# Constants in separate transfers, adaLN woven with the first h, x of later groups fetched ahead into another room, and the denominators' sum placed ahead of a product

## What was changed

It has four parts.

- cin, x, the bias table and the other constants get semaphores of their own. cin is transferred first, then the first piece of x and its halo, then the small constants and the rest of x. The bias table and tile 1's x are issued after the eighth adaLN slice has been multiplied, and the two exponentials of constants move to a step `tables` behind the first group's keys and values. The table's staging room moves to the second 8 chunks of `bigB`, for which tile 1's ninth gate waits.
- The first eight adaLN slices stand in pairs between the steps that form the first h; each quarter of the modulation has its own event.
- The x of tiles 2 to 5 is transferred twice: once into `mixed1`, as soon as the last product of w_ff2 of the tile before has been made (the norm ahead of layer 1 reads it there), and once into `xA`/`xB` as before, for the residual sum.
- On VectorE the sum of a block's denominators and the sink (`dd`) stands ahead of the next block's first product of exponentials and bias table (`pr`). TensorE's order is not affected by this part.

```diff
--- before.py
+++ after.py
@@ -163,13 +163,16 @@
         u = [[] for _ in range(8 if cur else 4)]
         if cur:
             u[0] += [("sc",) + cur + (0,)]
+            if prv:
+                u[1] += [("dd",) + prv]
             u[1] += [("pr",) + cur + (0,)]
             u[2] += [("sc",) + cur + (1,)]
             u[3] += [("pr",) + cur + (1,)]
             u[4] += [("sc",) + cur + (2,)]
             u[5] += [("pr",) + cur + (2,)]
         if prv:
-            u[1 if cur else 0] += [("dd",) + prv]
+            if not cur:
+                u[0] += [("dd",) + prv]
             u[2 if cur else 1] += [("rd",) + prv]
             u[4 if cur else 3] += [("oo",) + prv]
         f += u
@@ -210,9 +213,9 @@
         if c:
             S += [("ssq", "pre1", 0, 0, c - 1)]
     S += [("ssq", "pre1", 0, 0, 7), ("rstd", "pre1", 0, 0)]
-    S += [("ada", 0, s) for s in (4, 5, 6, 7, 0, 1, 2, 3)]
     for i in range(5):
         if i < 4:
+            S += [("ada", 0, 4 + i), ("ada", 0, i)]
             S += [("xr", "pre1", 0, 0, 2 * i), ("xr", "pre1", 0, 0, 2 * i + 1)]
         if i:
             S += [("hh", "pre1", 0, 0, 2 * i - 2), ("hh", "pre1", 0, 0, 2 * i - 1)]
@@ -241,6 +244,8 @@
             S += seg
             S += weave(kvq(B) + gates(B, 0), [[("diag", g, l, i)] for i in range(4)], [3, 6, 9, 12])
             S += [("save", g, l)]
+            if (g, l) == (0, 0):
+                S += [("tables",)]
             mods = (later if l == 0 else later1) if g == 0 else []
             S += weave(alternate(gates(A, 1), gates(B, 1), 2), mods[:4], range(3, 4 * len(mods[:4]), 4))
             convA = [[("conv", A, l, m)] for m in range(8)]
@@ -477,7 +482,7 @@
     ustl = sb("ustl", [128, NCH, 32], F32)
     kout, vout, scst = rD[:, 0:256], rD[:, 256:512], rD[:, 512:768]
     cstage = expS[:, 0, 0:136]
-    bstage = big[1][:].rearrange("p c t -> p (c t)")[:, 0:4096].bitcast(F32)
+    bstage = big[1][:].rearrange("p c t -> p (c t)")[:, 8 * TW:8 * TW + 4096].bitcast(F32)
     pall = es.enter_context(nc.psum_tensor("pall", [128, 4096], F32))
 
     def bank(i):
@@ -491,7 +496,9 @@
     v_evac, v_u, v_norm, v_hb, v_prob, v_rd, v_mlp, v_set, v_kv = (signal(n) for n in ("v_evac", "v_u", "v_norm", "v_hb", "v_prob", "v_rd", "v_mlp", "v_set", "v_kv"))
     w_here = [signal("w_here%d" % i, 16) for i in range(NW)]
     x_here = [[signal("x_here%d_%d" % (i, j), 16) for j in range(4)] for i in range(2)]
+    x_ahead = [[signal("x_ahead%d_%d" % (i, j), 16) for j in range(4)] for i in range(2)]
     xh_here = signal("xh_here", 16)
+    bias_here, cin_here = signal("bias_here", 16), signal("cin_here", 16)
     c_here, id_here, sc_here = signal("c_here", 16), signal("id_here", 16), signal("sc_here", 16)
     y_out = [signal("y_out%d" % i, 16) for i in range(2)]
     kv_out, cv_out, cache_out = signal("kv_out", 16), signal("cv_out", 16), signal("cache_out", 16)
@@ -510,6 +517,10 @@
     def sq_view(key, lo):
         g = Geo(key[1], key[2])
         return sqb[g.S][:, plan.sq[key] % NSQ, g.off + lo:g.W]
+
+    def x_of(which, t, l):
+
+        return mixed1[t % 2] if which == "pre1" and l == 0 and t >= 2 else xT[t % 2]
 
     def lo_of(which, t, l):
         g = Geo(t, l)
@@ -824,6 +835,8 @@
             elif kind == "q":
                 a_evac.done(copy(big[g.S][:, 24 + s[3], g.lo:TW], mid, scale=0.125), (s,))
             elif kind == "gate":
+                if (t, l, s[3]) == (1, 0, 8):
+                    act.wait_ge(a_set, "E")
                 a_evac.done(e.activation(out=big[g.S][:, s[3], g.lo:TW], in_=mid, func=AF.Sigmoid), (s,))
             elif kind == "cg":
                 m = s[3]
@@ -854,7 +867,7 @@
             a_sq.done(e.activation(out=sq_view(key, g.lo), in_=bank(b)[:, g.off + g.lo:g.W], func=AF.Square), key)
             if kind == "ff2" and l == 0 and t >= 2:
                 act.wait_ge(y_out[g.S], t - 2)
-            act.wait_ge(v_set, "der", l, kg)
+            act.wait_ge(v_set, "der", l, kg, m // 2)
             a_evac.done(e.activation(out=dst[g.S][:, m, g.lo:g.P], in_=bank(b)[:, g.off + g.lo:g.off + g.P], func=AF.Identity,
                                      scale=der[:, l, kg, m, 0:1]), (s[:4],))
 
@@ -867,7 +880,7 @@
                 act.wait_ge(ps_full, ("ssq",) + prior)
             lo = lo_of(which, t, l)
             if which == "pre1" and l == 0:
-                act.wait_ge(x_here[g.S][c // 2], t)
+                act.wait_ge((x_ahead if t >= 2 else x_here)[g.S][c // 2], t)
             elif which == "pre1":
                 act.wait_ge(v_norm, "x", "post2", t, 0, c // 2)
             else:
@@ -877,7 +890,7 @@
                 a_sq.done(e.activation(out=sqb[0][:, plan.sq[key] % NSQ, 0:128], in_=xh[:, c, :], func=AF.Square))
                 a_sq.done(e.activation(out=sq_view(key, 0), in_=xT[0][:, c, :], func=AF.Square), key)
             else:
-                a_sq.done(e.activation(out=sq_view(key, lo), in_=xT[g.S][:, c, lo:TW], func=AF.Square), key)
+                a_sq.done(e.activation(out=sq_view(key, lo), in_=x_of(which, t, l)[:, c, lo:TW], func=AF.Square), key)
 
         def rms(s):
             _, which, t, l = s
@@ -905,8 +918,8 @@
             ka, kb = (0, 1) if which == "pre1" else (3, 4)
             lo = lo_of(which, t, l)
             act.wait_ge(v_norm, "xr", which, t, l, c)
-            act.wait_ge(v_set, "der", l, ka)
-            act.wait_ge(v_set, "der", l, kb)
+            act.wait_ge(v_set, "der", l, ka, c // 2)
+            act.wait_ge(v_set, "der", l, kb, c // 2)
             prev = before(t, l)
             if which == "pre2":
                 act.wait_ge(ps_full, ("bg", t, l, 7))
@@ -935,9 +948,12 @@
         for s in steps:
             kind = s[0]
             if kind == "start":
+                act.wait_ge(cin_here, "c")
+                a_set.done(e.activation(out=scT[:].rearrange("p c n -> p (c n)"), in_=cstage, func=AF.Silu), ("scT",))
+            elif kind == "tables":
                 act.wait_ge(c_here, "all")
-                a_set.done(e.activation(out=scT[:].rearrange("p c n -> p (c n)"), in_=cstage, func=AF.Silu), ("scT",))
                 a_set.done(e.activation(out=es_t[:], in_=es_t[:], func=AF.Exp), ("es",))
+                act.wait_ge(bias_here, "bias")
                 a_set.done(e.activation(out=E[:].rearrange("p a h i -> p (a h i)"), in_=bstage, func=AF.Exp), ("E",))
             elif kind in ("k", "v", "q", "gate", "cg", "bg", "ff1"):
                 evac(s)
@@ -993,7 +1009,7 @@
             dst = der[:, l, k, m0:m0 + 2, :]
             dve.wait_ge(ps_full, s)
             dve.wait_ge(c_here, "all")
-            names = [("der", l, k)] if sl % 4 == 3 else []
+            names = [("der", l, k, sl % 4)]
             if gofs is None:
                 v_set.done(tt(dst, pv, bb, ALU.add), (s,), *names)
                 return
@@ -1139,6 +1155,8 @@
             dve.wait_ge(a_evac, (kind, t, l, c + 1))
             if g.last:
                 dve.wait_ge(v_evac, (kind, t, l, c + 1))
+            if which == "post1" and l == 0:
+                dve.wait_ge(x_here[g.S][i], t)
             rv = rstd[g.S][:, g.off + g.lo:g.W].unsqueeze(1).to_broadcast([128, 2, TW - g.lo])
             mv, xv = src[g.S][:, c:c + 2, g.lo:TW], xT[g.S][:, c:c + 2, g.lo:TW]
             v_norm.done(tt(mv, mv, rv, ALU.mult), ("m", which, t, l, i))
@@ -1158,13 +1176,14 @@
                 if Geo(p[1], p[2]).last:
                     dve.wait_ge(v_hb, *p)
             if which == "pre1":
-                dve.wait_ge(x_here[g.S][c // 2], t)
+                if l == 0:
+                    dve.wait_ge((x_ahead if t >= 2 else x_here)[g.S][c // 2], t)
             tv = tmp[:, tmp_of[s[1:]], :]
             if lo < 0:
                 v_norm.done(tt(tv[:, 0:128], xh[:, c, :], rstd[0][:, 0:128], ALU.mult))
                 v_norm.done(tt(tv[:, 128:512], xT[0][:, c, :], rstd[0][:, 128:512], ALU.mult), ("xr",) + s[1:])
             else:
-                v_norm.done(tt(tv[:, g.off + lo:g.W], xT[g.S][:, c, lo:TW], rstd[g.S][:, g.off + lo:g.W], ALU.mult), ("xr",) + s[1:])
+                v_norm.done(tt(tv[:, g.off + lo:g.W], x_of(which, t, l)[:, c, lo:TW], rstd[g.S][:, g.off + lo:g.W], ALU.mult), ("xr",) + s[1:])
 
         def normed_sample(s):
             _, which, t, l, c = s
@@ -1228,9 +1247,9 @@
                 v_set.done(e.memset(epsc[:], EPS), ("eps",))
             elif kind == "ada":
                 ada(s)
-                if s == ("ada", 0, 3):
-                    dve.wait_ge(a_set, "E")
-                    v_set.done(tt(Esn[:], E[:, 1], bdm.unsqueeze(1).to_broadcast([128, 16, 64]), ALU.mult), ("Esn",))
+            elif kind == "tables":
+                dve.wait_ge(a_set, "E")
+                v_set.done(tt(Esn[:], E[:, 1], bdm.unsqueeze(1).to_broadcast([128, 16, 64]), ALU.mult), ("Esn",))
             elif kind == "xc":
                 cx(s)
             elif kind == "uhead":
@@ -1286,21 +1305,33 @@
```

(26 more changed lines are left out.)

## The computation

```python
def trunk_layer(x, c, ...):                      # two layers, one after the other
    mod = silu(c) @ w_ada + b_ada                # adaLN: sh1, sc1, ga1, sh2, sc2, ga2
    h = rms_norm(x, g_pre1) * (1 + sc1) + sh1
    b_g, c_g, xc, q, k, v, gates = split(h @ w_in)
    y_conv = (b_g * short_conv(c_g * xc)) @ w_br_conv
    # window attention of 128, softmax with a sink in the denominator, and a bias by distance
    y_attn = attention(q, k, v, rel_table, sinks) @ w_br_attn
    g_conv, g_attn = split(sigmoid(gates))
    mixed = (g_conv * y_conv + g_attn * y_attn) @ w_o
    x = x + ga1 * rms_norm(mixed, g_post1)
    h2 = rms_norm(x, g_pre2) * (1 + sc2) + sh2
    ff = square(relu(h2 @ w_ff1)) @ w_ff2
    return x + ga2 * rms_norm(ff, g_post2)
```

## Where the time went without the edit

| | |
|---|---|
| three timed runs | 2592.95, 2627.28 and 2881.11 us |
| the profiled execution, its own time | 2591.1 us |
| its span on the slowest core (core 1) | 2589.6 us |
| TensorE (PE) busy | 2390.7 us, 92% of the span |
| ScalarE (ACT), VectorE (DVE), GpSimd (POOL) busy | 1049.1, 903.7, 246.8 us |
| chain that ended last | PE 80%, DVE 6%, issue 5%, DMA 5%, ACT 4% |
| mean granted clock of TensorE, by core | 0.990 to 0.993 |
| in the first 70 us: `bigB<-bias` | 1024 KB, 36.1 us to landing |
| `xA<-xin`, four pieces | 384 KB each, 24.8 us to landing (median) |
| `xB<-xin`, four pieces | 384 KB each, 43.3 us to landing (median) |
| `wslot<-w_ada` and `wslot<-w_in`, 18 slices | 512 KB each, 21.9 and 20.0 us to landing (median) |

### Its profile

The page is one execution under the profiler, slowest core; times in us unless marked ns, Lnnn a source line. Parts: engine busy times, 40 slices in busy tenths (PEclk is TensorE's granted clock), DMA queues, the critical chain, the costliest instruction groups (busy, mean ns, idle before and its releaser), DMA issues.

```text
span 2589.6 us, 43270 instructions; the slowest of 8 cores (2580.4 to 2589.6 us)
## 1 busy us (share of the span) xinstructions
PE 2390.7 (92%) x15888; PEld 1408.0 (54%) x15888; DVE 903.7 (35%) x1729; ACT 1049.1 (41%) x1984; POOL 246.8 (10%) x471
## 2 busy tenths in 40 slices
PE   1999899899999799989999989988998999999997
PEld 0655455565667454546555545645454565555564
DVE  1155431225531216551033543022554305254412
ACT  2543442354252355263264344235425416442521
POOL 1111010111111010001010000000000100100000
PEclk9999999999999899999999999989999999999999
DMA  8888565879767794337465355566443645744542
GB/s 173 128 135 133 88 98 89 140 117 155 128 101 117 166 160 72 66 66 131 73 101 96 66 95 94 88 143 130 80 92 66 115 82 86 123 76 82 96 80 77
DMA packets 77451, 272.30 MB, mean 105 GB/s; under 512 B 9344, under 2 KB 11648, under 8 KB 77056
## 3 DMA queue, kind: packets, MB, share of 16 engines
q0 software_dynamic: 67248, 244.38, 56.9%
q1 hardware_dynamic: 10000, 25.14, 3.3%
HBM read 504.12 MB, written 13.65 MB: 200 GB/s over the span
## 4 chain that ended last, share of the span: by engine, by line
PE 80%; DVE 6%; issue 5%; DMA 5%; ACT 4%; SPq 0%; DVEq 0%; POOL 0%; ACTq 0%; POOLq 0%
PE pall L533 80%; DMA bigB<-bias 1%; DVE bigB L972 1%; DMA xA<-xin 1%; ACT sqB L854 1%; DVE bigA L972 1%; DVE regB L972 1%; DMA wslot<-w_ff 1%; DVE rD L972 1%; ACT regB L917 1%; DVE tmp L972 1%; DMA xB<-xin 1%; DMA wslot<-w_ada 1%; DVE regA L972 0%; ACT pall L889 0%
## 5 line engine op out<-in xcount | busy, mean ns | idle before, releaser
L533 PE MATMUL pall<-regB,wslot 128*128 128x384 bf16 x3888 | 670.0, 326 | 20.6 <-DVE rD L972 11.7
L533 PE MATMUL pall<-regA,wslot 128*128 128x384 bf16 (+4 forms) x3888 | 643.2, 319 | 14.7 <-DVE rD L972 6.6
L533 PEld LDWEIGHTS pall<-regB,wslot 128*128 128x128 bf16 x3888 | 375.6, 98 | 278.4 <-issue 39.9
L533 PEld LDWEIGHTS pall<-regA,wslot 128*128 128x128 bf16 x3888 | 372.9, 98 | 245.7 <-issue 37.8
L533 PE MATMUL pall<-bigB,wslot 128*128 128x384 bf16 (+1 forms) x2752 | 469.3, 325 | 2.5 <-DVE bigB L972 2.5
L533 PE MATMUL pall<-bigA,wslot 128*128 128x384 bf16 (+1 forms) x2688 | 438.9, 318 | 8.6 <-DMA wslot<-w_ff 5.5
L533 PEld LDWEIGHTS pall<-bigB,wslot 128*128 128x128 bf16 (+1 forms) x2752 | 262.9, 98 | 175.5 <-issue 11.8
L533 PEld LDWEIGHTS pall<-bigA,wslot 128*128 128x128 bf16 x2688 | 262.0, 98 | 162.0 <-issue 14.4
L854 ACT ACTIVATE sqA<-pall 128x384 bf16<-128x384 f32 (+1 forms) x96 | 45.5, 474 | 424.7 <-PE pall L533 424.6
L1273 POOL DMA_DIRECT2D wslot<-w_ff x192 | 101.3, 529 | 942.2 <-PE pall L533 942.2
L841 ACT ACTIVATE bigB<-pall 128x384 bf16<-128x384 f32 x192 | 94.3, 491 | 153.4 <-PE pall L533 153.4
(11 more groups left out here) (117 smaller groups left out, 1709.9 us busy)
## 6 DMA issues: line engine op xcount, KB each, us to landing
wslot<-w_ff POOLq DMA_DIRECT2D x192, 512.0 KB, 6.8
wslot<-w_in POOLq DMA_DIRECT2D x150, 512.0 KB, 8.2
wslot<-w_ada POOLq DMA_DIRECT2D x48, 512.0 KB, 10.3
wslot<-w_brc POOLq DMA_DIRECT2D x24, 512.0 KB, 6.3
wslot<-w_bra POOLq DMA_DIRECT2D x24, 512.0 KB, 6.1
wslot<-w_o POOLq DMA_DIRECT2D x24, 512.0 KB, 7.4
xA<-xin SPq DMA_DIRECT2D x12, 384.0 KB, 15.6
xB<-xin SPq DMA_DIRECT2D x12, 384.0 KB, 7.0
```

The lines of the kernel that those rows point to most:

```text
L533: return e.matmul(out, lhsT=lhsT, rhs=rhs, start=start, stop=stop, **kw)
```

## Expected

The prediction took TensorE to bound the kernel, so gains come from its stalls: 17 + 26 - 8 + 11 = 46 us off about 2592, giving 2546 us, 2522 to 2580 in 8 of 10 cases.

## Timing with the edit

Faster: a run takes 0.66% less time than it did.

The changed kernel took 2576.48 us (median of four runs, 2574.46 to 2578.55). Held against 2592.95 and 2594.82 us before, the ratio is 0.9934, 95% interval 0.9914 to 0.9953: it is faster, clear of the noise, but only by 0.7%, 17 us, where 46 were forecast. Some executions of a program on 8 cores are slowed on one die or both, whatever the kernel, and all ratios and times compared here leave them out.

What follows compares the result with a forecast made beforehand.

Steps and rivals of the forecast that it cites:

- the stated range: Whole kernel: 2522 to 2580 us in 8 of 10 cases, around a forecast of 2546 us.
- The two group ends: At two group ends, TensorE's stall mostly goes with x ahead: 13 us gained at each, 26 in all, before give-back.
- what could be given back: At each group end, late slices or stores may give back 4 us, 8 in all, from 6 MB read twice.
- its four stretches: Slow stretches at the group end: 79 matmuls issued in 30 us, worth 12.7 us, so 17 us lost.
- the prize: At a group end, 17 us are lost to x's landing and the clock; 13 us counted as gained.
- The start: Kernel start: dense work begins near 46 us instead of 65.90; 17 us gained after tile 1's x and table compete.
- The denominators: TensorE's 18.3 us of waits, 20 times, for VectorE's sum behind a product of about 1.2 us: 11 us gained.
- The way to slower: Start and both ends: w_in slices over 20 us late, clock falling, time 2610 us; slower by over 2% given 0.03.

## Review

### Why the prediction was wrong

The main cause is the x fetched ahead: the next group's x, brought into another room before the stores of y, the result of layer 2. It was forecast to gain 13 us at each of two group ends and to give 4 back at each, 18 in all; it lost 9.5 (6.2 at the first end, 3.3 at the second). The change came out at 17 us and not at 46, mostly for this. With the fetch ahead undone and the rest of the change kept, the profiled execution took 2563.91 us against 2574.46, and the two ends took 73.1 and 70.5 us, as before the change (72.8 and 70.4).

That the time still lies inside the stated range, near its slow end of 2580 us, is luck: the denominators' part gave 6.6 us more than was counted and hid as much of the loss.

**The two group ends: the step that failed.** The prediction took the 17 us that TensorE loses at a group end for the price of x's landing and of the clock behind it, and took most of it out. The wait for the squares of x did go. But h, the normed and modulated x and the next thing made, is written into the room where y waits for its store, so it cannot come before y's four stores have landed. Before the change they landed within 16.0 and 14.7 us (the slowest of the four, at the first and the second end) and were hidden behind the later x. After it they need 32.9 and 28.9 us, and ScalarE waited 23.2 us for them at the first end; TensorE stood idle, its clock at 0.50.

The stores became slower because of the fetch ahead: with it undone they landed in 16.5 and 14.9 us again. What makes it slow them is shown for the second end and in part for the first. Since the change, SyncE's queue carries the four pieces of x ahead, issued some 4 us before the first store, and then a store and a piece of x's second copy four times over. The alternation of store and copy stood in the kernel before too and did no harm there; it does only behind a fetch ahead. With all four stores ahead of the copy, and nothing else altered, the kernel took 2557.74 us, and the slowest store landed after 29.3 us at the first end and 16.6 at the second. With the copy over 100 us later, the profiled execution took 2557.44 us, and the landings were 27.0 and 14.1 us. So the fetch ahead is a gain only when the stores precede the copy, and in this form at the second end alone: 62.4 us there against 70.4 before the change, but 75.0 against 72.8 at the first.

At the first end the size of the runs matters besides. Tile 0's stores take the last 256 of its 384 columns, in runs of 1 KB, while the others' are 3 KB. Stored over the whole width, with the late copy, they carry 1.5 times the bytes and land after 19.2 us in place of 27.0, and the one comparable execution took 2548.51 us. The runs of 1 KB are not new either, and landed in 16.0 us before the change; like the alternation, they cost time only beside the fetch ahead. The Trainium skill ("DMA: Bandwidth & Descriptors", Queues, rings and completion order) says that each DMA engine goes round the queues that have work and switches only between packets. The measured landings fit that, if short runs make small packets: such a queue gets fewer bytes a turn beside the w_in slices in GpSimd's queue.

A third part is read from the traces but was not tried by itself. TensorE's early stall used to hold back the w_in slices, which wait for ring slots. In the profiled cores, 4 slices were issued in the 25 us after the first store before the change (the last at 879.04 us), and 7 in 22 us after it, as GpSimd's lines of the timeline show, first before:

```profile
856.43 0.53 POOL L1273 DMA_DIRECT2D wslot<-w_in  x1 [2.07 <-PE pall L533]
860.09 0.53 POOL L1273 DMA_DIRECT2D wslot<-w_in  x1 [3.13 <-PE pall L533]
871.45 0.53 POOL L1273 DMA_DIRECT2D wslot<-w_in  x1 [10.84 <-PE pall L533]
879.04 0.53 POOL L1273 DMA_DIRECT2D wslot<-w_in  x1 [7.07 <-PE pall L533]
```

and then after:

```profile
837.98 0.53 POOL L1292 DMA_DIRECT2D wslot<-w_in  x1 [2.07 <-PE pall L544]
841.63 0.53 POOL L1292 DMA_DIRECT2D wslot<-w_in  x1 [3.12 <-PE pall L544]
844.56 0.53 POOL L1292 DMA_DIRECT2D wslot<-w_in  x1 [2.40 <-PE pall L544]
848.70 0.53 POOL L1292 DMA_DIRECT2D wslot<-w_in  x1 [3.61 <-PE pall L544]
851.62 0.53 POOL L1292 DMA_DIRECT2D wslot<-w_in  x1 [2.40 <-PE pall L544]
855.28 0.53 POOL L1292 DMA_DIRECT2D wslot<-w_in  x1 [3.13 <-PE pall L544]
857.88 0.53 POOL L1292 DMA_DIRECT2D wslot<-w_in  x1 [2.07 <-PE pall L544]
```

In all 8 cores and at both ends, the 22 us after the first store hold 3 or 4 slices in every kernel without the fetch ahead, and 6 or 7 in every kernel that has it. The engine that no longer waits asks for its weights sooner, and they take their share beside the very stores that it will wait for next. This alone is not enough: at the second end, where the runs are 3 KB, the stores landed in 14.1 us beside the same 7 slices (7 in every core) once the copy was out of their way. How much it adds at the first end stays open. The prediction did name late stores among what could be given back, at 4 us an end, but saw them as a matter of 6 MB more beside DMA engines at 1.00 to 1.31 of their share (in one of its four stretches it was 0.58), not of who is served first.

The size that it gave to the prize was nearly right for one end: with the copy late, the second end took 58.1 us against 70.4 before, a gain of 12.3 where 13 were counted. The first end, from which the 13 had been read, gave 7.6 at best (65.2 us, with the late copy and the wide store).

**The start: right in kind, too large.** The forecast was that dense work would begin at 46 us in place of 65.90 and that 17 us would be kept. x did land at 36.7 us, as counted (37). The step from there was mis-sized: from the end of the adaLN products at 42.3 us to an unbroken pace at 50.7 us TensorE is held by VectorE and ScalarE making the first h. So dense work came 15 us earlier, not 20. Tile 1's x, now issued at 42 us and landed at 65.2 us, took more of it back: its squares held TensorE for 2.2 us and the clock was at 0.66 from 65 to 70 us, and from 60 to 70 us 34 matmuls were issued where 64 pass at full pace, which is about 4.7 us. When the first keys are saved, 9.7 us are left of the 17 forecast.

**The denominators: right, too small.** TensorE waited 18.3 us for the sum of the denominators, which stood behind a product on VectorE, and 11 us were counted. With this part alone the kernel took 2574.89 us, 17 us less, and those waits fell to 0.9 us. The product took 1.2 us and the longest of the waits 1.4, so nearly the whole wait was that product; nothing else stood close behind it, and no discount was due.

**The way to slower**, weight slices of w_in late by over 20 us at the start and at each end: it did not come. In the changed kernel TensorE's waits name no slice of w_in; they name w_ff slices with 4.6 us in all (5.5 before) and w_ada slices with 1.5.

The three terms together, start, group ends and denominators: 17 + 18 + 11 = 46 forecast; 9.7 - 9.5 + 17.6 = 17.8 measured, by the medians of the cores.

### What to carry to other kernels

When a wait is taken away, list what else the next instruction waits for, above all the events that write after read in a shared room puts on it, and when those came; the gain ends at the second of them. A store whose landing frees a room that is wanted soon belongs ahead of every load in its queue that is wanted later, and, where it shares the engines with other transfers, in runs as long as the layout allows. Small waits of an engine that sets the pace, 20 of 0.9 us each, can be worth more than the long one that catches the eye, and a swap of two steps may remove them whole.

### What the runs showed of the hardware

With the copy late, the total that the DMA engines moved hardly changed with the size of the stores' runs, 212 and 210 GB/s from 838 to 862 us, while the slowest landing went from 27.0 to 19.2 us. I had not expected that 1.5 MB in runs of 3 KB would land sooner than 1 MB in runs of 1 KB beside the same weights. That the number of packets sets a queue's share is the reading that fits; it was not measured by itself. Order within one queue moved a landing still more: at the second end 28.9 us with the copy's pieces between the stores, 16.6 us with the same pieces behind them.

The stores of the second end, whose runs are 3 KB in every kernel, land in 14 to 17 us wherever x is not fetched ahead or no copy stands among them. So some 3 to 5 us of the first end's landing, 19.2 us at best with x fetched ahead, stay open.
